# Start-up loads and the first routing steps of a hybrid decoder layer are reordered

**Trace summary.** One profiled execution on the slowest core, in us unless ns is written; L12 is line 12 of the kernel. 1 busy time (PEld: TensorE's weight loads), 2 busy tenths in 40 slices (PEclk: granted clock), 3 DMA queues, 4 the chain that ended last, 5 costly groups with the idle time before them and its releaser, 6 DMA issues.

```text
span 3928.6 us, 34496 instructions
## 1 busy us (share of the span) xinstructions
PE 3038.7 (77%) x11854; PEld 1934.0 (49%) x11854; DVE 2595.3 (66%) x3613; ACT 586.5 (15%) x1115; POOL 1335.8 (34%) x875
## 2 busy tenths in 40 slices
PE   6999989977999979769354544554279999996692
PEld 5999989975555545446121112222144444442241
DVE  2688930035777776757688888889864555657758
ACT  4444320011010100011100002222330000000000
POOL 2000000003433333413567665776312222334324
PEclk9999999988999989889667677776599999998796
DMA  4222367759999998959999999998659999999998
GB/s 124 86 86 85 94 189 241 238 183 347 341 390 382 363 384 329 373 221 383 363 414 405 404 400 369 404 377 326 260 192 362 386 378 386 418 418 414 419 421 328
DMA packets 396371, 1245.69 MB, mean 317 GB/s; under 512 B 22801, under 2 KB 270353, under 8 KB 271023
## 3 DMA queue, kind: packets, MB, share of 16 engines
q0 software_dynamic: 120720, 876.60, 55.5%
q1 hardware_dynamic: 264958, 357.12, 26.5%
q10 hardware_dynamic: 10577, 10.56, 0.8%
HBM read 1233.04 MB, written 12.00 MB: 317 GB/s over the span
## 4 chain that ended last, share of the span: by engine, by line
DMA 33%; PE 25%; DVE 21%; issue 12%; POOL 5%; ACT 1%; SPq 1%; DVEq 0%; POOLq 0%; ACTq 0%
DMA region<-in_v_tab_dram,region 24%; PE ps L1570 12%; DMA region<-in_u_tab_dram,region 7%; DVE region L1398 7%; POOL region L600 5%; DVE region L1346 4%; PE ps L1553 3%; PE ps L1555 3%; PE ps L1554 3%; DVE region L1337 2%; DVE region L1295 1%; DVE region L1292 1%; DVE region L1294 1%; DVE region L1291 1%; DVE region L1293 1%
## 5 line engine op out<-in xcount | busy, mean ns | idle before, releaser
L600 POOL DMA_INDIRECT region<-in_u_tab_dram,region x544 | 870.4, 1600 | 1817.9 <-DVE region L1398 731.3
L1570 PE MATMUL ps<-region,region 128*128 128x160 f32 (+1 forms) x5120 | 1206.2, 399 | 62.0 <-DMA region<-in_w_out_dram 18.5
L1570 PEld LDWEIGHTS ps<-region,region 128*128 128x128 f32 x5120 | 851.4, 194 | 408.6 <-issue 42.7
L1398 DVE SCALAR_TENSOR_TENSOR region<-region,region 128x2048 f32<-128x2048 f32 x384 | 869.9, 2287 | 139.1 <-DMA region<-in_u_tab_dram,region 138.6
L1800 PE MATMUL ps<-region,region 128*128 128x512 f32 x2048 | 886.3, 595 | 79.8 <-DMA region<-in_v_tab_dram 79.0
L1346 DVE SCALAR_TENSOR_TENSOR region<-region,region,region 128x2048 f32<-128x2048 f32 x224 | 526.7, 2351 | 555.7 <-DMA region<-in_v_tab_dram,region 544.5
L1800 PEld LDWEIGHTS ps<-region,region 128*128 128x128 f32 x2048 | 389.9, 191 | 575.6 <-issue 487.2
L1748 PE MATMUL ps<-region,region 128*128 128x512 f32 x512 | 355.2, 859 | 317.5 <-DMA region<-in_v_tab_dram,region 292.9
L600 POOL DMA_INDIRECT region<-in_v_tab_dram,region x288 | 427.3, 1484 | 195.9 <-DVE region L1346 106.7
L1748 PEld LDWEIGHTS ps<-region,region 128*128 128x128 f32 x512 | 139.3, 286 | 518.9 <-issue 492.8
L1337 DVE SCALAR_TENSOR_TENSOR region<-region,region 128x2048 f32<-128x2048 f32 x160 | 363.1, 2286 | 25.8 <-DMA region<-in_u_tab_dram,region 25.8
(11 more groups left out here) (222 smaller groups left out, 1675.1 us busy)
## 6 DMA issues: line engine op xcount, KB each, us to landing
region<-in_v_tab_dram SPq DMA_DIRECT2D x128, 1024.0 KB, 9.1
region<-in_w_in_dram SPq DMA_DIRECT2D x192, 512.0 KB, 4.3
region<-in_w_out_dram SPq DMA_DIRECT2D x64, 512.0 KB, 4.8
region<-in_w_q_dram SPq DMA_DIRECT2D x64, 512.0 KB, 5.9
region<-in_w_a_dram SPq DMA_DIRECT2D x32, 512.0 KB, 5.0
region<-in_w_b_dram SPq DMA_DIRECT2D x32, 512.0 KB, 4.7
region<-in_u_tab_dram,region POOLq DMA_INDIRECT x544, 10.0
region<-in_x_prompt_dram SPq DMA_DIRECT2D x7, 1024.0 KB, 15.9
```

The source lines that it names most:

```text
L600: pool.indirect_dma_start(out=slot, out_offset=None, in_=rows_ap, in_offset=bass.IndirectOffsetOnAxis(ap=idx[:, k:k + 1], axis=0)).then_in ...
L1398: stt(out=u_b[s], in0=u_b[s], scalar=1.0, in1=xn_tile(UNITS_A + u), op0=ALU.mult, op1=ALU.mult, accum_out=dots[u % 2][:, k:k + 1]).then_in ...
L1570: last = mm(outs[n][:, 0:WIDTH[g]], wide[s][:, q, n * P:(n + 1) * P], rhs(k), start=(k == 0), stop=(k == n_k - 1))
```

**Starting point.**

| | before |
|---|---|
| median of 3 runs | 3921.98 us (3921.55 to 3926.96) |
| profiled execution, its own time / its span | 3930.56 / 3928.6 us |
| PE busy | 3038.7 us (77%) |
| DVE busy | 2595.3 us (66%) |
| POOL busy | 1335.8 us (34%) |
| ACT busy | 586.5 us (15%) |
| chain that ended last | DMA 33%, PE 25%, DVE 21%, issue 12%, POOL 5% |
| DMA | 1245.69 MB, mean 317 GB/s |

**Reference program.**

```python
def _trunk(x, rnn_conv, rnn_h, cm_conv, p):
    xn = _rmsnorm(x, p['g_mix'][l])
    xr, yr, ca, cb, ga, gb = _split_cols(xn @ p['w_in'][l])
    ...
    merged = jax.nn.sigmoid(ga) * branch_a + jax.nn.sigmoid(gb) * branch_b
    x = x + merged @ p['w_out'][l]
    x = x + _peer(_rmsnorm(x, p['g_ffn'][l]), p['w_q'][l], p['keys1'][l], p['keys2'][l],
                  p['u_tab'][l], p['v_tab'][l])

def block(xb):                       # inside _peer, 128 tokens
    q = (xb @ w_q).astype(f32).reshape(PEER_BLOCK, PEER_HEADS, 2, D_HALF)
    s1 = jnp.einsum('thd,hkd->thk', q[:, :, 0], keys1)
    s2 = jnp.einsum('thd,hkd->thk', q[:, :, 1], keys2)
    v1, i1 = lax.top_k(s1, PEER_TOPK)
    v2, i2 = lax.top_k(s2, PEER_TOPK)
    cand = (v1[..., :, None] + v2[..., None, :]).reshape(...)
    sv, si = lax.top_k(cand, PEER_TOPK)
    e = ...                          # 16 experts for each token and head
    act = jax.nn.gelu(jnp.einsum('thkd,td->thk', u_tab[e], xb))
    return jnp.einsum('thk,thkd->td', softmax(sv) * act, v_tab[e])
```

**Modification.** The sample tile is loaded once, into 32 rows, ahead of the prompt; the other rows of its column of sums are set to 1. Its squares come first. The twelve small loads are issued from ScalarE's queue, and GpSimd issues state and keys only after the prompt has landed. In group 0 the scores of head 0 come right behind its own query product, so before the product of head 1, and those of head 1 behind the product of head 2 as before. On VectorE the three clears move behind `channels_out`, two of them behind the first `route`. The dots 0 to 2 move from behind `fifth_tile(3)` to behind `fifth_tile(2)`, and two rather than four follow `fifth_tile(3)`.

```diff
-STEPS_Q = {2: (0, 0), 3: (0, 4), 4: (4, 8), 5: (8, 10), 6: (10, 12), 7: (12, 14)}
+STEPS_Q = {2: (0, 3), 3: (3, 5), 4: (5, 8), 5: (8, 10), 6: (10, 12), 7: (12, 14)}
...
         def _(sp):
+            sp.dma_start(xt[0:TS, NT - 1, :], xs_rows).then_inc(x_in[NT - 1], 16)
             for t in range(NT - 1):
                 sp.dma_start(xt[:, t, :], x_prompt[0, t * P:(t + 1) * P, :]).then_inc(x_in[t], 16)
-            for g in range(4):
-                sp.dma_start(xt[g * TS:(g + 1) * TS, NT - 1, :], xs_rows).then_inc(x_in[NT - 1], 16)
-
-            for r, src in [(R_WR, w_rconv[0]), (R_BR, b_rconv), (R_BRG, b_r), (R_BIG, b_i), (R_LAM, lam),
...
-                sp.dma_start(rows[r:r + src.shape[0], :], src).then_inc(rows_in, 16)
...
             step.link(nc.gpsimd.memset(small[:, 64:65], EPS))
+            step.link(nc.gpsimd.memset(ssq, 1.0))
...
             nc.gpsimd.memset(glupad[:, 0:CW - 1], 0.0).then_inc(const_ready, 1)
+            for t in range(NT - 1):
+                pool.wait_ge(x_in[t], 16)
             cm = state_cm_conv.rearrange("l (a b) j n -> a (l b j) n", a=2)
...
+            for r, src in [(R_WR, w_rconv[0]), (R_BR, b_rconv), (R_BRG, b_r), (R_BIG, b_i), (R_LAM, lam),
...
+                act.dma_start(rows[r:r + src.shape[0], :], src).then_inc(rows_in, 16)
...
-            for t in range(NT):
-                act.wait_ge(x_in[t], 64 if t == NT - 1 else 16)
-                sum_squares(t, xt, 0)
+            for n, t in enumerate((NT - 1, 0, 1, 2, 3)):
+                rows_t = slice(0, TS if t == NT - 1 else P)
+                act.wait_ge(x_in[t], 16)
+                act.wait_ge(ssq_ready, n)
+                nc.scalar.activation(junk[rows_t], xt[rows_t, t, :], ACT.Square,
+                                     accum_out=ssq[rows_t, t:t + 1]).then_inc(ssq_ready, 1)
             root(1)
...
             for t in range(NT):
-                ts_(xt[:, t, :], xt[:, t, :], rstd[:, t:t + 1], None, ALU.mult).then_inc(xn_ready, 1)
+                rows_t = slice(0, TS if t == NT - 1 else P)
+                ts_(xt[rows_t, t, :], xt[rows_t, t, :], rstd[rows_t, t:t + 1], None, ALU.mult).then_inc(xn_ready, 1)
...
             normalise_rows(0)
+            channels_out(0)
             link(nc.vector.memset(sc_s, 0.0))
+            fifth_tile(0)
+            route(0)
             link(nc.vector.memset(xa[TS:2 * TS, 1, :], 0.0))
             link(nc.vector.memset(xa[2 * TS:4 * TS, 1, :], 0.0))
-            channels_out(0)
-            fifth_tile(0)
-            route(0)
             fifth_tile(1)
...
-                    if h:
-                        score(g, h - 1, 0)
-                        score(g, h - 1, 1)
+                    if h > 1 or h == g:
+                        score(g, h - 1 + (h == 0), 0)
+                        score(g, h - 1 + (h == 0), 1)
```

More of the change, by code:

```diff
@@ L442, in _ @@
         def _(sp):
+            sp.dma_start(xt[0:TS, NT - 1, :], xs_rows).then_inc(x_in[NT - 1], 16)
             for t in range(NT - 1):
                 sp.dma_start(xt[:, t, :], x_prompt[0, t * P:(t + 1) * P, :]).then_inc(x_in[t], 16)
-            for g in range(4):
-                sp.dma_start(xt[g * TS:(g + 1) * TS, NT - 1, :], xs_rows).then_inc(x_in[NT - 1], 16)
-            for r, src in [(R_WR, w_rconv[0]), (R_BR, b_rconv), (R_BRG, b_r), (R_BIG, b_i), (R_LAM, lam),
-                           (R_WC, w_cconv[0]), (R_BC, b_cconv), (R_LNG, ln_g), (R_LNB, ln_b),
-                           (R_GM, g_mix.rearrange("l (a n) -> (l a) n", n=CH)),
-                           (R_SRC, state_rnn_conv.rearrange("l b j n -> (l b j) n")), (R_SH, state_rnn_h[0])]:
-                sp.dma_start(rows[r:r + src.shape[0], :], src).then_inc(rows_in, 16)
             def piece(s, w, half, col, free):
@@ L690, in _ @@
                 act.sem_inc(s, 1)
+            for r, src in [(R_WR, w_rconv[0]), (R_BR, b_rconv), (R_BRG, b_r), (R_BIG, b_i), (R_LAM, lam),
+                           (R_WC, w_cconv[0]), (R_BC, b_cconv), (R_LNG, ln_g), (R_LNB, ln_b),
+                           (R_GM, g_mix.rearrange("l (a n) -> (l a) n", n=CH)),
+                           (R_SRC, state_rnn_conv.rearrange("l b j n -> (l b j) n")), (R_SH, state_rnn_h[0])]:
+                act.dma_start(rows[r:r + src.shape[0], :], src).then_inc(rows_in, 16)
             def high(slots, use):
@@ L696, in high @@
                     nc.scalar.activation(whi[s], wraw[s], ACT.Copy).then_inc(hi_ready[s], 1)
-            def sum_squares(t, x, n):
-                act.wait_ge(ssq_ready, n * NT + t)
-                nc.scalar.activation(junk, x[:, t, :], ACT.Square, accum_out=ssq[:, t:t + 1]).then_inc(ssq_ready, 1)
             def root(n, tiles=slice(0, NT)):
```

**Estimate beforehand.** The prediction took the chain of waits as the bound: loads at the start, then TensorE's eight products and waits for weights in group 0. Its terms, 10 + 2 + 16 = 28 us, gave 3894 us, range 3880 to 3910.

**After the run.** About level: a run takes 0.3% less time than it did.

| | before | after |
|---|---|---|
| median | 3924.72 us (12 runs, 3920.4 to 3937.19) | 3914.32 us (12 runs, 3902.72 to 3923.33) |
| profiled execution, its time / its span | 3930.56 / 3928.6 us | 3908.5 / 3906.7 us |
| PE / DVE busy | 3038.7 / 2595.3 us | 3035.8 / 2594.8 us |

The kernel became faster by 10.4 us: ratio 0.997, 95% interval 0.9959 to 0.9982, which is 7 to 16 us. Forecast were 28.

A forecast was written before the change was run, and what follows sets the result against it.

The forecast's parts named there:

- The start, forecast at 10 us: Loads at the start: with the sample first and smaller, the first stage's products begin some 10 us earlier, carried over by TensorE.
- The small loads came in time: Start of the kernel: the small loads in their own queue should land before the scaling is done; no separate size.
- the last prompt tile would land at 16 to 18 us: Start of the kernel: state and keys no longer share the engines, so the last tile lands at 16 to 18 us.
- The clears: Group 0: TensorE's 2.10 us wait for a VectorE copy that stood behind the clears goes; counted as 2 us.
- Dots one product earlier, and so some 20 us sooner: Group 0's queries: three dots begin one product earlier, at about 858 us, so their buffers are refilled some 20 us sooner.
- 16 us of the 20 reach group 1: Group 0's queries: TensorE's eight products and waits for weights then limit, so 16 of the 20 us count.
- the case in which the kernel becomes slower: Group 0: earlier gathers compete with query weights; waits ahead of six products, 35 us, eat the 28; near 3929 us, chance 0.03.
- What follows only shifts: From group 1 on: the same 14 dots are done when group 1 begins, so the rest only shifts.

**Why the prediction was right in its direction and wrong in its size.**

The main cause of the measured outcome: the reordered queries, which were to bring the larger part, brought about 5 us of the 16 counted, since TensorE's first wait for query weights came earlier together with the gathers; the start brought most of what the times show. The forecast was 28 us: 10 for the start, 2 for the clears, 16 for the queries. With the start alone changed the kernel took 3913.96 us, as fast as with the whole change (3914.32 us, and 3911.2 us when it was run again), against 3922.4 to 3925.5 for the kernel before; with scores, clears and dots alone it took 3920.84 us. By these times the start gave 10.4 us and the rest 3.5 (from 12 faster to 1 slower); the traces below give 6.0 and 7.2. The noise doesn't decide between these two splits, but both leave the rest far under the 18 forecast.

**The start, forecast at 10 us: right in kind, but too much.** The sample no longer arrives last, and that gave its 7.5 us of delay (27.23 for 19.71 us). The small loads came in time, as forecast: TensorE turned them at 23.63 us, and VectorE's scaling ended at 29.25. The rest of the term was an estimate that the last prompt tile would land at 16 to 18 us, once the state and the keys no longer share the transfer engines. It landed at 19.32 us (18.7 to 19.3 in the five traces with the new start, 19.0 to 19.7 in the three with the old one). The row of the transfer engines around that point shows that they were full, and then not:

```profile
12.00:16.00 4.00, 0.00 (x0) 0.00 (x0) 0.00 (x0) 2.05 (x3) 0.00 (x0) 1.00 1.01 361
16.00:20.00 4.00, 0.00 (x0) 0.00 (x0) 0.00 (x0) 2.05 (x3) 0.03 (x1) 1.00 0.78 199
```

These are the windows from 12 to 20 us after the change, and the last two columns are the busy share of the engines and GB/s. The first weights are now issued at 3.51 us, directly behind the prompt, and the small tensors beside it. By 19.32 us SyncE's queue had moved 5.44 MB, and the sample and the prompt are only 4.46 of them; so about 1 MB of the first weights had come with the prompt (an estimate from these sizes), as much as the 1.06 MB of state and keys that had come by then before. That this holds the last tile is likely, but no run tried it. The first product of the first stage began 7.4 us earlier on average (63.77 to 65.04 us in the three traces with the old start, 56.22 to 57.22 in the five with the new one). By the scaling behind the merge (798.81 to 802.11 us and 794.16 to 795.46) 6.0 us of it are left, so not all was carried over.

**The clears, moved behind TensorE's turn to channels: right.** From that scaling to the first query it is 17.7 us in every trace with the old order and 15.5 or 15.6 with the new one, a gain of 2.2 us where 2 were counted.

**Dots one product earlier, and so some 20 us sooner: this step failed first.** The first scores did come one product earlier, and the gathers with them. But one product with its scores is only some 10 us. Before the change the scores of the third and the fourth head came at 859.08 and 877.14 us, 18 us apart, because TensorE's first wait for query weights (5.89 us) and the slow matmuls behind it lay between them. Dots at about 858 us supposed that this wait would no longer stand in front of them; the 20 us also hold the 2 us of the clears, which the sum counts once more. The wait came along: it stood in the fifth product and now stands in the fourth, ahead of the third head's scores (5.34, 5.28 and 5.80 us in the three traces with the new order of scores and dots). So the dots began 10.7, 9.7 and 8.8 us earlier behind the first query, not 20.

The wait follows the gathers. The first gather was issued at 853.12 us before the change and at 834.56 after, and the wait began 9.2 and 8.8 us behind it; in all eight traces it began 8.3 to 9.5 us behind, also where the scores were early and the dots at their old places. The first gathers before, and after:

```profile
853.12 1.04 POOL L600 DMA_INDIRECT region<-in_u_tab_dram,region  x1 [263.24 <-DVE region L1324]
```

```profile
834.56 1.04 POOL L596 DMA_INDIRECT region<-in_u_tab_dram,region  x1 [252.34 <-DVE region L1326]
```

The transfer engines were not full ahead of the gathers, and were full in the wait. The last two columns of these rows are again their busy share and GB/s, first the kernel before, then after:

```profile
842.60:853.10 10.50, 10.50 (x81) 10.50 (x80) 8.85 (x35) 2.98 (x11) 0.00 (x0) 1.00 0.71 219
862.31:868.20 5.89, 0.00 (x1) 0.00 (x1) 0.00 (x0) 0.00 (x0) 0.00 (x0) 0.82 1.04 379
```

```profile
824.00:834.50 10.50, 10.50 (x80) 10.50 (x79) 8.66 (x34) 0.79 (x4) 0.00 (x0) 1.00 0.64 204
843.36:848.70 5.34, 0.00 (x1) 0.00 (x1) 0.00 (x0) 0.52 (x4) 0.00 (x0) 0.95 1.02 391
```

In the wait after the change GpSimd's queue, which carries the gathers, took 54.6% of the engines' time and SyncE's, which carries the weights, 47.1%. No run left the gathers out, so this rests on the traces.

The Trainium skill, in "DMA: Bandwidth & Descriptors", section "Queues, rings and completion order", says that each transfer engine takes the queues it has work for in turn, packet by packet. The two shares agree with that; the turns themselves no run here shows.

**16 us of the 20 reach group 1: this step failed too.** TensorE's waits for VectorE went from 15.3 to 4.1 us, as earlier dots were to bring it. More waits for weights came in their place: 14.8 and 13.3 us in two traces of the whole change and 20.2 with the scores, clears and dots alone, for 12.0 and 10.7 in the kernel before and 9.6 with the start alone. Early scores without early dots did neither: 16.6 us of waits for VectorE, 10.0 for weights, and a stage of 112.4 us. The stage from the first query to group 1's start was 106.8, 104.5 and 113.7 us long with the new order of scores and dots and 114.7, 112.4 and 112.8 with the old one, 5.0 us less on average. The prediction named this competition and kept it for the case in which the kernel becomes slower; as a smaller loss it belonged into the likeliest case.

After such a wait TensorE also starts slowly, in the kernel before too (a granted clock of 0.50 of full speed in the 3.8 us behind its 5.89 us wait). After the change its granted clock was 0.56 of full speed in the 3.3 us behind the 5.34 us wait, so mostly the lower of its two levels (1.2 of 2.4 GHz), and 1.00 in the 4.8 us behind that:

```profile
848.70:852.00 3.30, 3.30 (x14) 3.30 (x15) 0.00 (x0) 0.00 (x0) 0.00 (x0) 0.56 0.93 298
852.00:856.80 4.80, 4.80 (x37) 4.80 (x37) 0.00 (x0) 0.00 (x0) 0.00 (x0) 1.00 0.49 154
```

The 48 matmuls there took 8.18 us, and at the pace of an undisturbed product (8.86 us for 64) they would have taken 6.6 (an estimate from that row). The Trainium skill, in "TensorE: Matmul & The Clock Gate", section "HAM oscillation — how this bites in real kernels", describes the same: waits for transfers between pieces of matmul work throw the clock back, and the next piece starts slowly. This window agrees.

**What follows only shifts: nothing speaks against it.** From group 1's start to the end the eight traces took 2974 to 2995 us, without order by the start. Together the averages give 6.0 + 2.2 + 5.0 = 13 us, and 10.4 were measured, with 7 to 16 in the interval; so little is left for a loss further on.

**What stays open.** In the two traces of the whole change group 1 began 15.5 us earlier than in the two of the kernel before (means of 916.2 and 931.7), more than the 10.4 us of the medians; both executions of the whole change were faster than their medians, and whether a typical one has the shorter query stage can't be told from these. Nor is it shown why the reordered stage took 113.7 us, with 20.2 us of waits for weights, when the start was left as it was. And with only half of the query weights loaded the kernel took 3898.87 us, 15.5 under the whole change, though group 1 began only 4.5 us earlier than in its first trace; that kernel multiplies stale weights in the other half, so it fetches other rows, and its time isn't that of the same work.

**What to carry to other kernels.**

When a gather is started earlier, ask what is loading at that moment: the transfers that it displaces can make the other engine wait, and ahead of the very step that was to profit. Before counting on getting ahead of a wait, ask what causes it: if the cause moves with the change, the wait moves too. Read the wait that takes over when one is removed, and count it in the likeliest case. A gain in a stage of 115 us shows in the trace of that stage, while the whole time of this kernel spreads by 20 us from run to run; so compare stages over several traces before trusting a pair of them.

**What the runs showed that was not expected.**

The last prompt tile came no earlier though a megabyte of keys and most of a megabyte of state were moved out of its way: 19.32 us for 19.71. Only about half of that had come before it in the first place (1.06 MB by 19.32 us), and about as much of the first weights took its place. And half of the query weights' bytes left most of the waits for them: 11.3 us for 14.8, in five waits instead of three; in the first of them the engines were still full (1.02 busy, 349 GB/s), 87.8% of their time with gathers. One kernel's stretch from group 1's start to the end differed by 10 us (2994.1 and 2984.1) and by 16 us (2989.8 and 2974.1) between two executions.
